# Fourth layer's attention: probabilities times values in two rounded products, with high and low values side by side

### Which function is being tuned?

```python
def blockwise_dense_attention(q, k, v, kc, vc, scale):
    kall = jnp.concatenate([kc, k], axis=1)
    vall = jnp.concatenate([vc, v], axis=1)
    def one_block(qblk):
        s = jnp.einsum('bqhd,bkhd->bhqk', qblk, kall) * scale
        p = jax.nn.softmax(s, axis=-1)
        return jnp.einsum('bhqk,bkhd->bqhd', p, vall)
```

### What does the change do?

For the fourth layer alone, the probabilities are split into a high part (ScalarE's rounded copy, now of all six blocks) and a low part (VectorE's difference, `low_probabilities`). The values are stored as rounded high and low parts, 64 columns each, side by side for each head, so one rounded matmul has 128 columns. Six blocks take two matmuls each, accumulated in one place; high and low columns are added by a reduction in `normalise`, and then scaled. A PSUM bank now holds four units instead of eight, so groups, divisions and turns are of four units. The score evacuation with its minimum is one instruction over 768 columns. The projection of the values gets a subtraction on VectorE for each of its six blocks. `pt_low` is new memory; the value pairs lie over tensors that are no longer needed.

```diff
-                self.early, self.zeros = early, zeros
+                self.early, self.zeros = early, zeros
+                self.pt_low, self.size = pt_low, 4 if pt_low is not None else 8
...
+                if unit.get("whole"):
+                    n = sum(piece[2] for piece in unit["keys"])
+                    dve.tensor_tensor_reduce(self.row(u, 0, n), self.scores_ps(u, 0, n),
+                                             self.zeros.broadcast_to([128, n]), 1.0, unit["init"], ALU.add, ALU.min,
+                                             tmp["nm"][:, u % 16:u % 16 + 1]).then_inc(self.biased, 1)
+                    return
...
-                        if t >= 2:
+                        if t >= 2 and self.pt_low is not None:
+                            pe.wait_ge(self.odd_copied, t - 1)
+                        elif t >= 2:
...
+                    if self.pt_low is not None:
+                        out = ps[:, 6 + g % 2, 128 * (u % 4):128 * (u % 4) + 128]
+                        for b, pair in enumerate(units[u]["v"]):
+                            cols = slice(128 * b, 128 * b + 128)
+                            pe.matmul(out, tmp["pt"][:, u % 2, cols], pair, start=(b == 0), stop=False)
+                            m = pe.matmul(out, self.pt_low[:, u % 2, cols], pair, start=False, stop=(b == blocks - 1))
+                        m.then_inc(self.pv_done, 1)
+                        return
...
+            def low_probabilities(self, dve, u):
+                for t in self.range_of(u) if u < len(self.units) else ():
+                    _, b, nb = self.tgroups[t]
+                    cols = slice(128 * b, 128 * (b + nb))
+                    self.wait(dve, self.even_copied, t + 1)
+                    dve.tensor_tensor(self.pt_low[:, u % 2, cols], ps[:, 4 + t % 2, 0:128 * nb],
+                                      self.tmp["pt"][:, u % 2, cols].bitcast(F32), ALU.subtract
+                                      ).then_inc(self.odd_copied, 1)
...
-                        if t % 2 == 0:
+                        if t % 2 == 0 or self.pt_low is not None:
                             self.copy_pt(act, lambda o, i: act.activation(o, i, ACT.Copy), t, self.even_copied)
...
             def odd_copies(self, dve, u):
+                if self.pt_low is not None:
+                    self.low_probabilities(dve, u)
+                    return
...
+                    if self.pt_low is not None:
+                        dve.tensor_reduce(out, ps[:, 6 + g % 2, :].rearrange("p (u s d) -> p u d s", u=4, s=2), AX,
+                                          ALU.add).then_inc(self.den_done, 1)
+                        self.wait(dve, self.den_done, g + 1)
+                        dve.tensor_tensor(out, out, inv.rearrange("p (u d) -> p u d", d=1).broadcast_to([128, 4, 64]),
+                                          ALU.mult).then_inc(self.out_done, 1)
+                        return
...
+                def low_values(j):
+                    dve.wait_ge(self.v_hi, j + 1)
+                    dve.tensor_tensor(self.values["dst"](j, 1), self.value_ps(j), self.values["dst"](j, 0).bitcast(F32),
+                                      ALU.subtract).then_inc(self.v_out, 1)
...
                     if i == L:
+                        for j in range(4):
+                            low_values(j)
                         for k in self.turn_after.get(i, ()):
                             turn(k)
                     for k in self.ends.get(i - 1, ()):
                         scale(k)
+                    if i == L:
+                        for j in range(4, self.BLOCKS):
+                            low_values(j)
```

More of the change, by code:

```diff
@@ L973, in program, with __init__ @@
         class Attention:
-            def __init__(self, S, tmp, units, groups, turns, q_wide=None, ahead=2, wide_by_act=True, after=None, stack=None, early=0, q_rest=None, zeros=None):
+            def __init__(self, S, tmp, units, groups, turns, q_wide=None, ahead=2, wide_by_act=True, after=None, stack=None, early=0, q_rest=None, zeros=None, pt_low=None):
                 self.early, self.zeros = early, zeros
+                self.pt_low, self.size = pt_low, 4 if pt_low is not None else 8
                 self.q_rest, self.q_twice = q_rest, S("q_twice") if q_rest is not None else None
@@ L1024, in __init__ @@
                 for g in sorted(turns):
-                    for p in range(len(turns[g]) // 4):
-                        at, bank = 8 * g + 9 + 2 * p, 6 + g % 2
-                        if 8 * g + 8 >= len(units):
+                    for p in range(len(turns[g]) // (self.size // 2 if pt_low is not None else 4)):
+                        at, bank = self.size * (g + 1) + 1 + 2 * p, 6 + g % 2
+                        if self.size * (g + 1) >= len(units):
                             at, bank = len(units), 6 + g % 2
@@ L1051, in range_of, with chunks_of @@
                 return range(self.t_end[u - 1] if u else 0, self.t_end[u])
+            def chunks_of(self, g):
+                return min(4, len(self.turns[g]))
             @staticmethod
@@ L1106, in exp @@
                 self.wait(act, self.biased, u + 1)
-                if u % 8 == 0 and u >= 16:
-                    self.wait(act, self.out_done, u // 8 - 1)
+                if u % self.size == 0 and u >= 16:
+                    self.wait(act, self.out_done, (u - 16) // self.size + 1)
                 act.activation(self.row(u, 0, n), self.row(u, 0, n), ACT.Exp,
@@ L1130, in bias @@
                     self.wait(dve, self.turned, self.t_end[u - self.rows])
-                if u % 8 == 0 and u >= 16:
-                    self.wait(dve, self.out_done, u // 8 - 1)
+                if u % self.size == 0 and u >= 16:
+                    self.wait(dve, self.out_done, (u - 16) // self.size + 1)
+                if unit.get("whole"):
[4 more added lines that the diff above has]
+                    return
                 at, nm, last = 0, tmp["nm"][:, u % 16:u % 16 + 1], len(unit["keys"]) - 1
@@ L1194, in turn @@
                         self.wait(pe, self.chunk_lo, k)
-                    for j in range(4):
+                    for j in range(self.chunks_of(g)):
                         m = pe.transpose(ps[:, bank, 128 * j:128 * j + 128], self.turns[g][4 * p + j][0], ident[:, :])
@@ L1211, in copied @@
                 def copied(u):
+                    if self.pt_low is not None:
+                        self.wait(pe, self.odd_copied, self.t_end[u])
+                        return
                     for odd, s in ((0, self.even_copied), (1, self.odd_copied)):
@@ L1219, in values @@
                         free(pe)
-                    g = u // 8
-                    if u % 8 == 0 and g >= 2:
+                    g = u // self.size
+                    if u % self.size == 0 and g >= 2:
                         self.wait(pe, self.out_done, g - 1)
@@ L1224, in values @@
                             self.wait(pe, self.chunk_lo, self.turned_by[g - 2])
+                    blocks = len(units[u]["v"])
+                    if self.pt_low is not None:
[6 more added lines that the diff above has]
+                        return
                     for b, v in enumerate(units[u]["v"]):
@@ L1305, in normalise @@
                 def normalise(g):
-                    r = 8 * (g % 2)
-                    sums, inv = tmp["sums"][:, r:r + 8], tmp["inv"][:, r:r + 8]
-                    self.wait(dve, self.exped, 8 * g + 8)
+                    size = self.size
+                    r = size * g % 16
+                    sums, inv = tmp["sums"][:, r:r + size], tmp["inv"][:, r:r + size]
+                    self.wait(dve, self.exped, size * (g + 1))
                     if self.groups[g]["minus_sinks"] is not None:
@@ L1315, in normalise @@
                     self.wait(dve, self.inv_done, g + 1)
-                    self.wait(dve, self.pv_done, 8 * g + 8)
+                    self.wait(dve, self.pv_done, size * (g + 1))
                     if self.groups[g]["free_after"] is not None:
@@ L1340, in vector @@
                         beside(dve)
-                    if u >= 1 and (u - 1) % 8 == 7:
-                        normalise((u - 1) // 8)
+                    if u >= 1 and u % self.size == 0:
+                        normalise(u // self.size - 1)
                     for g, p, bank, k in (*(self.turn_steps.get(u - 1, ())),
@@ L1565, in __init__ @@
                 self.rotated, self.cos_done, self.sin_done, self.out_done = S("rot"), S("cos"), S("sin"), S("hout")
-                self.v_mm, self.v_out = S("v_mm"), S("v_out")
+                self.v_mm, self.v_hi, self.v_out = S("v_mm"), S("v_hi"), S("v_out")
                 L = len(items)
@@ L1674, in scalar @@
                         act.wait_ge(self.st.used, self.values["tile"] + 1)
-                    act.activation(self.values["dst"](j), ps[:, self.value_bank(j), :], ACT.Copy).then_inc(self.v_out, 1)
```

(42 more changed lines are left out.)

### Where does the old version spend its time?

One profiled execution on the slowest core, in us unless ns is written; L12 is line 12 of the kernel. 1 busy time (PEld: TensorE's weight loads), 2 busy tenths in 40 slices (PEclk: granted clock), 3 DMA queues, 4 the chain that ended last, 5 costly groups with the idle time before them and its releaser, 6 DMA issues. The chain is left out here.

```text
span 3795.4 us, 52487 instructions
## 1 busy us (share of the span) xinstructions
PE 3681.0 (97%) x19210; PEld 3100.7 (82%) x19210; DVE 2584.1 (68%) x4522; ACT 1439.7 (38%) x2574; POOL 330.7 (9%) x460
## 2 busy tenths in 40 slices
PE   8999999999999999999999999999999999999999
PEld 6888777888888877788887899889999878687888
DVE  6667674767766767567676478477777674647887
ACT  4222454222422234542224467333222454534332
POOL 0000021000000001200000011101212100001221
PEclk9999999999999999999999999999999999999999
DMA  6443312433444322134322111021111110002232
GB/s 246 136 135 100 110 35 90 147 130 122 141 138 133 116 72 78 62 117 137 129 89 76 51 57 46 28 78 56 67 67 67 68 47 1 28 24 90 93 106 84
DMA packets 96049, 341.38 MB, mean 90 GB/s; under 512 B 10816, under 2 KB 13248, under 8 KB 95069
## 3 DMA queue, kind: packets, MB, share of 16 engines
q1 hardware_dynamic: 73728, 264.96, 20.6%
q0 software_dynamic: 17152, 63.66, 5.1%
q10 hardware_dynamic: 4956, 9.90, 0.7%
HBM read 335.64 MB, written 7.39 MB: 90 GB/s over the span
## 5 line engine op out<-in xcount | busy, mean ns | idle before, releaser
L268 PE MATMUL ps<-h_hi,w_hi 128*128 128x512 f32 (+1 forms) x2194 | 861.1, 392 | 14.1 <-DVE w_lo L223 7.8
L269 PE MATMUL ps<-h_lo,w_hi 128*128 128x512 f32 (+1 forms) x2194 | 850.0, 387 | 0.0
L270 PE MATMUL ps<-h_hi,w_lo 128*128 128x512 f32 (+1 forms) x2194 | 849.8, 387 | 0.0
L223 DVE TENSOR_TENSOR w_lo<-w_first_raw,w_hi 128x1024 fp32r<-128x1024 f32 x243 | 297.1, 1223 | 312.4 <-ACT w_hi L208 312.2
L208 ACT ACTIVATE w_hi<-w_first_raw 128x1024 fp32r<-128x1024 f32 x241 | 255.0, 1059 | 652.2 <-PE ps L270 645.6
L268 PEld LDWEIGHTS ps<-h_hi,w_hi 128*128 128x128 f32 x2194 | 413.1, 188 | 107.0 <-DVE w_lo L223 12.3
L269 PEld LDWEIGHTS ps<-h_lo,w_hi 128*128 128x128 f32 x2194 | 413.3, 188 | 84.9 <-issue 3.4
L270 PEld LDWEIGHTS ps<-h_hi,w_lo 128*128 128x128 f32 x2194 | 412.9, 188 | 84.6
L268 PE MATMUL ps<-a_hi,w_hi 128*128 128x512 f32 x752 | 292.8, 389 | 6.8 <-DVE x L863 6.8
L270 PE MATMUL ps<-a_hi,w_lo 128*128 128x512 f32 x752 | 291.1, 387 | 0.0
L269 PE MATMUL ps<-a_lo,w_hi 128*128 128x512 f32 x752 | 291.0, 387 | 0.0
(11 more groups left out here) (369 smaller groups left out, 7245.4 us busy)
## 6 DMA issues: line engine op xcount, KB each, us to landing
w_first_raw<-in_w_first SPq DMA_DIRECT2D x213, 512.0 KB, 3.5
w_raw<-in_w_first SPq DMA_DIRECT2D x105, 512.0 KB, 3.4
shared<-in_w_ada POOLq DMA_DIRECT2D x96, 512.0 KB, 4.6
w_first_raw<-in_w_mlp SPq DMA_DIRECT2D x64, 512.0 KB, 3.5
w_raw<-in_w_mlp SPq DMA_DIRECT2D x64, 512.0 KB, 4.1
w_first_raw<-in_w_even SPq DMA_DIRECT2D x16, 512.0 KB, 3.5
near_stage<-in_near POOLq DMA_DIRECT2D x32, 256.0 KB, 2.9
w_first_raw<-in_w_odd SPq DMA_DIRECT2D x16, 512.0 KB, 3.4
```

Source lines behind the costliest of these rows:

```text
L223: dve.tensor_tensor(lo, self.raw(n), hi.bitcast(F32), ALU.subtract).then_inc(self.lo_done, 1)
L268: pe.matmul(out, lhs[0], rhs[0], start=start, stop=False)
L269: pe.matmul(out, lhs[0], rhs[1], start=False, stop=False)
L270: return pe.matmul(out, lhs[1], rhs[0], start=False, stop=stop)
```

### What were the times without the change?

| | before |
|---|---|
| median of three runs | 3793.11 us (3789.34 to 3799.82) |
| the profiled execution's span | 3795.4 us |
| TensorE (PE) busy | 3681.0 us, 97% |
| VectorE (DVE) busy | 2584.1 us, 68% |
| ScalarE (ACT) busy | 1439.7 us, 38% |
| the value products of the fourth layer, L1226 on v | first start 3111.9, last start 3383.0 us |
| TensorE busy, 3150 to 3160 us | 10.00 of 10 us |
| VectorE and ScalarE busy, 3150 to 3160 us | 5.06 and 4.53 of 10 us |
| granted TensorE clock, whole span | 0.994 |

### What did the forecast say?

The prediction took a new ScalarE-VectorE loop, in place of TensorE, to set the fourth layer's pace: 26 us for it plus 7 us for low-value subtractions, 3793 + 33 = 3826 us, range 3785 to 3880.

### What happened to the run time?

Change in run time: +1.2%.

The changed kernel took 3839.82 us (median of four runs, 3836.01 to 3845.38) against 3795.02 us before: a ratio of 1.0116, 95% interval 1.0103 to 1.0128. It is slower by 45 us. Measured a second time, unchanged, it took 3829.12 us (3824.27 to 3835.73) against 3795.81 us: 1.0089, interval 1.0070 to 1.0108, 33 us.

The account below looks back on a forecast made before the run.

Parts of the forecast that it names:

- the turns: Fourth layer's attention: division and transposes of a finished group, now every four units, add some 0.05 us a unit.
- the loop: Fourth layer's units: exponential, copies, subtractions, minimum over ScalarE and VectorE take 3.6 us; with turns, 26 us over 64 units.
- the two subtractions: VectorE's low-probability subtractions in each fourth-layer unit: about 0.63 us for 512 columns, about 0.40 for 256.
- a rounded pass over 128 columns: TensorE's value products, fourth layer: twelve passes a unit cost the same or, if columns count, about 0.6 us less.
- The way to the other side: Fourth layer: the loop overlaps, TensorE keeps the pace, passes take half of 0.12 us: 3762 us; faster 0.15.
- the far side: Fourth layer's value products: narrow rounded columns move at the full-precision rate, values take twice as long, above 3880 us.
- The subtractions of the low values: VectorE, before each half's first scores in the fourth layer: six of about 0.6 us per half, 7 us more.

### Why was the prediction right?

**The main cause.** The change makes VectorE's subtraction of the low probabilities wait for ScalarE's rounded copy, while ScalarE's next exponential waits for the minimum that VectorE takes only after that subtraction. This loop sets 3.47 us from unit to unit in the fourth layer's 64 units (3.56 in the mean with the turns), where TensorE had set 3.24 (3.30). With VectorE doing the same amount of work on zeros, without waiting for ScalarE's copy, a unit took 3.26 us (3.32) and the kernel 3803.1 us, against 3829.1 for the changed kernel measured again and 3798.2 for the kernel before beside it. With the minimum in two instructions again, the loop's link grew by 0.27 us, the unit by the same to 3.73 to 3.74 us, and the kernel took 3848.4 us instead of 3829.1. The loop is most of the loss and not all of it. In the trace of the second measurement the fourth layer and what follows grew by 30 us: 20 of them lie in the two halves of eight heads, of which the kernel without the waiting took back 15, and 10 lie before, between and behind the halves.

**The loop as a sum.** The prediction added it up from the rows of before to 3.6 us and another 0.05 for the turns, against 3.23 before: 26 us over 64 units. The mechanism was right. Measured, its links are 0.93, 0.61, 0.94 and 0.99 us, together 3.47. For the two subtractions the prediction counted 0.63 and 0.40, estimates for which it showed no row. Their records are 0.69 and 0.41 us long, yet from the start of the first to the start of the minimum pass only 0.94 us, since each record begins before the one ahead of it ends (the pair's row begins at 3150.94 and is 1.02 us long, the minimum begins at 3151.88). The turns came to less as well: 0.34 us every four units instead of 0.44 every eight is 0.03 us more a unit. The two stretches of 31 steps grew from 100.5 and 102.9 us to 109.8 and 113.3, together by 19.7 us: too large by about 6 us in the forecast.

**TensorE gains nothing.** The prediction left open whether a rounded pass over 128 columns costs the same 0.12 us as a full-precision record over 64, or half. It is the same: passes start 0.11 us apart (3151.24, 3151.35, 3151.46 us in the changed kernel), and with the loop cut a unit is back at 3.26 us, not at 2.6. A rounded pass over 256 columns had a distance of 0.12 us, so between 128 and 256 columns the columns aren't what counts. The Trainium skill, "TensorE: Matmul & The Clock Gate", section "LDWEIGHTS (loading the stationary operand)", gives a weight load as its columns divided by 1.2 in ns; by that, 128 columns are 107 ns, an estimate. The trace agrees: twelve loads a unit before and twelve after, 0.11 us apart in both. That the loads set this distance is the likely reading and not shown, since no run here had fewer of them.

**The way to the other side.** The 3762 us named for a faster outcome needed the loop to overlap and the narrow passes to take half of 0.12 us. Neither came: the loop is 3.47 us and the passes are 0.11 us apart. Nor did the far side, above 3880 us, for which narrow rounded passes had to be twice as slow as that.

**The subtractions of the low values.** Each half has six of them, forecast at 7 us in all before the first scores of the halves. Before the first half the time to the first exponential grew by 1.3 us; between the halves the gap grew by 4.1 us in the trace of the second measurement and by 7.1 in that of the first. In both TensorE idled 4 us before the second half's first scores, and a part of these then ran at half its clock. With these subtractions taken off VectorE (and the low part of the values left out) the gap was 69.3 us (68.0 before), the time to the first exponential 69.9 (69.7 before), and the kernel took 3823.2 us. So they cost 4 to 7 us: near the forecast in sum, but not 3.6 us in each half. They cost 1 us in the first and 3 to 6 in the second, where a part is the half clock, which the forecast did not have; that the sum agrees is in part luck.

**What the prediction did not have.** When the last unit's scores are done, its transposes, copy, subtraction and product follow one another and TensorE idles between them, here 1.66 us:

```profile
3403.08 0.84 PE L1219 MATMUL ps<-ident,arena 128*128 128x128 f32 x6 [1.66 <-DVE pt_lo L1280]
```

The windows over that run-out, with the granted clock third from the right, first in the changed kernel (second measurement):

```profile
3400.00:3410.00 10.00, 7.04 (x47) 6.74 (x45) 3.97 (x11) 2.99 (x8) 0.00 (x0) 0.73 0.00 0
3410.00:3415.00 5.00, 5.00 (x14) 3.92 (x13) 0.49 (x2) 0.45 (x2) 0.00 (x0) 0.52 0.00 0
```

then in the kernel before:

```profile
3380.00:3385.00 5.00, 4.16 (x37) 3.98 (x36) 1.23 (x3) 0.70 (x2) 0.00 (x0) 1.00 0.00 0
3385.00:3395.00 10.00, 10.00 (x46) 8.27 (x45) 2.11 (x5) 1.74 (x5) 0.00 (x0) 1.00 0.10 27
```

TensorE is busy 7.04 of 10 us, and the granted clock, 1.00 before, is 0.73 and then 0.52, so part of the run-out and of the projection behind it ran at half clock. The time from the last exponential to the end grew by 4.8 us. With VectorE not waiting for ScalarE's copies it grew by 2.2, and with the low values taken off VectorE as well not at all.

**The sum.** In the trace of the second measurement, against the trace before: 1.3 before the first half, 19.7 in the halves, 4.1 between, 4.8 behind, less 2.9 in the layers ahead, which the change doesn't touch: 27.0 us, the difference of the spans 3822.4 and 3795.4. The medians differ by 33 us; the trace is of the fastest of the four runs. Forecast was 33 (26 for the loop, 7 for the low values), 3826 us in all; both measurements, 3829 and 3840 us, are near it. Some of that agreement is luck: 6 us too many for the loop and 5 too few for the run-out offset each other. The first measurement, 45 us and so 12 above the forecast, holds a further 11 that went with a lower granted clock: in its trace the clock lay at half for 37.6 us of the first layers, which the change doesn't touch.

### What carries over to other kernels?

When a step is moved so that engine A hands to engine B work that B must do before the step which A waits for next, write out the ring of starts (each link from one start to the next) and compare its sum with the pace that the busiest engine sets; no engine of the ring needs to be full for it to bind. Here VectorE was busy for 64% and ScalarE for 52% of the time from 3160 to 3195 us. When matmuls are narrow, count TensorE's passes with their weight loads before its columns: going from twelve full-precision records of 64 columns to twelve rounded passes of 128 gave nothing here. And an instruction's length counts in full on such a ring and not at all off it; the same fusion of two minima into one was worth 0.27 us a unit in one kernel and zero in the other.

### What did the runs show of the hardware?

The same program lost 13 us before the changed code in one profile and none in another: in the first measurement's trace the granted clock lay at half for 20.5 us from 409.2 us and for 17.1 us from 1402.5 us, where the other traces had 3.4 us or nothing at either place. In the four runs of the first measurement the mean granted clock was 0.987 to 0.989, in the four of the second 0.990 to 0.993. Why the first four stayed lower is open; what follows is that a difference of 10 us between kernels measured in different groups has to be checked against the clock of both.

An idle of TensorE of 4 us before the second half cost more than 4 us: the same eight score records took 5.32 us in the first profile and 4.49 in the second, against 2.85 where the idle was 1.80 us and, in the first half of the changed kernel, 1.13 us:

```profile
3302.13 5.32 PE L1098 MATMUL ps<-k,q 128*128 128x512 f32 x8 [3.96 <-DVE v_pairs L1765]
```

From 3302 to 3307 us of that first profile the granted clock was 0.50.

Full-precision records of 64 columns and rounded passes of 128 both started 0.11 us apart, rounded passes of 256 columns 0.12 us.
